# An encoder layer on one core: half of the copies of projected blocks to DRAM issued by SyncE instead of ScalarE

## The chip, the core and the metric

The kernel runs on one core of a Trainium2 chip. The metric is the device time of one execution in microseconds. Three executions of the kernel before took 2831.32, 2824.33 and 2831.23 us, so the median is 2831.23 us.

## What is computed

Two sequences of 1024 tokens, 1024 wide, go through one encoder layer with the same weights, all in float32. Cut to what matters here:

```python
proj = rmsnorm(x) @ w_in                        # qa, ka, va, c_q, c_kv, k_rope
qa, ka = rope(qa), rope(ka)                     # mixer A: 8 heads x 64, three dilated windows
qb = rmsnorm(c_q) @ w_uq                        # mixer B: low-rank queries, keys and values
kv = rmsnorm(c_kv) @ w_ukv
mix = concat(rmsnorm(attn_a), rmsnorm(attn_b)) @ w_o
x = x + mix
x = x + (silu(gate) * val) @ w_down             # behind an up-projection and a width-3 convolution
```

## The kernel before, in words

Every product of the projections is made of three float32r matmuls (hi times hi, hi times lo, lo times hi). So each weight and each activation is split: ScalarE writes the rounded part (`w_hi`, line 951), and VectorE the rest (`w_lo`, line 1360).

The two sequences run one after the other through four phases. The change touches the first, the projections. It makes 54 blocks per sequence, numbered 0 to 53 and put into six slots in turn (block i into slot i % 6). Each is copied from its slot to DRAM, and the attention phases load it from there in another layout.

- **Block stage**, blocks 0 to 29, in two halves of 15 (one for each half of the tokens): two rotary query blocks, four query blocks, four key blocks, one small rotary key block, four value blocks, for mixer B. TensorE makes a block from 3 or 6 matmuls (`lora_block`, line 566), and may run six blocks ahead of VectorE. ScalarE writes a block's hi part into the slot (line 1047 or 1053, the rotary ones at 1074), VectorE the lo part (line 1420, 1422 or 1428). Between the halves ScalarE and VectorE split weight unit 2, and VectorE makes the rotary products of blocks 15 and 16 (lines 1447 to 1453).
- **Query and key stage**, blocks 30 to 45, for mixer A, in eight groups g = 0 to 7 of two blocks, 48 matmuls each. Groups 2u and 2u + 1 use weight unit 2 + u. Group 0 may start when block 25 is finished. VectorE makes the rotary products of a group (lines 1447 to 1453); then ScalarE writes one half of each block (line 1060) and VectorE the other (line 1439). Behind groups 0, 1 and 2 the two engines split units 3, 4 and 5, behind groups 5 and 6 units 6 and 7. TensorE may start group g when the blocks of group g - 2 are finished (line 605).
- **Values stage**, blocks 46 to 53: TensorE waits until all of units 2 to 7 are split (line 613), and then makes one block for each of eight token tiles. ScalarE and VectorE evict a half each (lines 1067 and 1434).

All weight units go through one staging tile, `wst`, of 1 MB. SyncE loads unit u as soon as unit u - 1 has been split (`load_unit`, line 318).

A finished block counts up the semaphore `s_blo`, and a landed copy the semaphore of its slot, `s_sl`. ScalarE issues all copies itself (`write_out`, line 1001): before it writes block i it issues the copy of block i - 2, and then waits until slot i % 6 is free (`slot_free`, line 1038). So the copy of a block stands behind the hi part of the next block in ScalarE's queue.

SyncE's order in this phase: load units 3 to 7, each at its own time (line 381); before unit 7 wait for the copies of blocks up to 37 and issue the 16 loads of the first two head pairs of mixer A (`load_a`, line 342); when block 45 is finished, load the mask (line 388); wait for the last six copies (`blocks_written`, line 337); then load values for mixer A (`load_values_a`, line 351). The next phase starts with the scores of mixer A; its first product of probabilities and values (line 660) waits for those loads.

Of the kernel before, what the change touches and what calls it, by code (L numbers as in the profile page):

```python
# [9 lines left out]
F32 = mybir.dt.float32  # L10
# [3 lines left out]
P = 128  # L14
# [7 lines left out]
ROT = 32  # L22
# [9 lines left out]
RES = 4  # L32
RJ = P // RES
# [3 lines left out]
MASK_W = MASK_RES + 3 * RES * WIN  # L37
# [9 lines left out]
U_C, U_QK, U_V = 2, 4, 2  # L47
U_IN = U_C + U_QK + U_V
# [7 lines left out]
HALF = 512  # L56
B_HALF = 15
B_BLOCKS = 2 * B_HALF
QK_BLOCKS = 4 * U_QK
V0 = B_BLOCKS + QK_BLOCKS  # L60
BLOCKS = V0 + NT
SLOTS = 6
# [17 lines left out]
def encoder_kernel(nc: bass.Bass, x_seqs, g_attn, w_in, g_q, w_uq, g_kv, w_ukv, g_out, w_o, g_ffn,  # L80
                   w_up, conv_wb, w_down, g_final, ident, cos_at, sin_at, cos_bt, sin_bt,
                   cos_b, sin_b, minus_log_count, out):
    with ExitStack() as ctx:
        def place(name, shape, dt, offset_kb):
            return nc.alloc_sbuf_tensor_at(name, shape, dt, offset=BASE + int(offset_kb * 1024))

        def scratch(name, shape):
            return nc.dram_tensor(name, shape, F32, kind="Internal").ap()

        def sem(name):  # L90
            return ctx.enter_context(nc.semaphore(name))
# [57 lines left out]
        d_qa = scratch("d_qa", (2, HEADS * 32, S))  # L149
        d_ka = scratch("d_ka", (2, HEADS * 32, S))  # L150
        d_va = scratch("d_va", (S, WA))
        d_qn = scratch("d_qn", (2, HEADS * HA, S))
        d_qr = scratch("d_qr", (2, 2, HEADS * 16, S))
        d_kn = scratch("d_kn", (2, HEADS * HA, S))
        d_kr = scratch("d_kr", (2, ROT, S))
        d_vb = scratch("d_vb", (HEADS * P, NT * P))
# [4 lines left out]
        logc = place("logc", [P, 2 * S], F32, R_Q + 56)  # L161
# [45 lines left out]
        def bank(i):  # L207
            return pair[i // 2][:, 512 * (i % 2):512 * (i % 2) + 512]
# [13 lines left out]
        s_blk, s_bhi, s_blo = sem("block_product_ready"), sem("block_hi_in_slot"), sem("block_lo_in_slot")  # L222
        s_rm, s_rr = sem("block_rotary_products"), sem("block_rotated")
        s_sl = [sem(f"slot_written_out{i}") for i in range(SLOTS)]
        s_logc = sem("log_count_landed")
# [28 lines left out]
        def await_(eng, semaphore, value):  # L254


            eng.wait_ge(semaphore, value)
            eng.sem_inc(s_passed, 1)  # L258
# [18 lines left out]
        def block_slot(i):  # L277
            return slot[i % SLOTS]

        def v_parts(i):  # L280
            return block_slot(i)[:].rearrange("p a n -> p (a n)").rearrange("p (h x) -> p h x", x=P)
# [3 lines left out]
        def _(sp):  # L285
# [25 lines left out]
            for s in range(N_SEQ):  # L311
# [6 lines left out]
                def load_unit(u):  # L318
                    await_(sp, s_wlo, s * U_ALL + u)
                    sp.dma_start(wst[:], w_in_v[:, :, (u - U_C) * COL:(u - U_C + 1) * COL]).then_inc(s_wst, 16)  # L320
# [16 lines left out]
                def blocks_written(n):  # L337

                    for i in range(n - SLOTS, n):
                        await_(sp, s_sl[i % SLOTS], s * SLOT_SEQ + 16 * (i // SLOTS + 1) + ONE)  # L340

                def load_a(hp):
                    e = hp % 2
                    for a in range(2):
                        rows = slice((2 * hp + a) * 32, (2 * hp + a + 1) * 32)
                        for r in range(2):
                            to = slice(a * HA + r * 32, a * HA + (r + 1) * 32)
                            sp.dma_start(q2[e][to], d_qa[r, rows, :]).then_inc(s_opa[e], 16)
                            sp.dma_start(k2[e][to], d_ka[r, rows, :]).then_inc(s_opa[e], 16)
# [28 lines left out]
                    sp.dma_start(v2[h % 2][:].rearrange("p t c -> p (t c)").bitcast(F32),  # L378
                                 d_v[h * P:(h + 1) * P, :]).then_inc(landed[h % 2], 16)

                for u in range(3, U_IN):
                    load_unit(u)
                    if u == U_QK + 2:
                        blocks_written(B_BLOCKS + 8)
                        load_a(0)
                        load_a(1)
                await_(sp, s_blo, s * BLOCKS + V0)
                sp.dma_start(logc[:, 0:MASK_W], minus_log_count).then_inc(s_logc, 16)
                blocks_written(BLOCKS)
                load_values_a(0)  # L390
                load_values_a(1)
# [521 lines left out]
        def _(act):  # L913
# [43 lines left out]
            for s in range(N_SEQ):  # L957
# [20 lines left out]
                for t in range(NT):  # L978
# [4 lines left out]
                    c = cr[t % 2]  # L983
# [17 lines left out]
                def write_out(i):  # L1001

                    if i < B_BLOCKS:
                        hf, j = i // B_HALF, i % B_HALF
                        tok = slice(hf * HALF, (hf + 1) * HALF)
                        rows = ROT if j == 10 else P
                        if j < 2:
                            d = d_qr[:, j, :, tok]
                        elif j < 10:
                            d = (d_qn if j < 6 else d_kn)[:, (j - 2) % 4 * P:((j - 2) % 4 + 1) * P, tok]  # L1010
                        elif j == 10:
                            d = d_kr[:, :, tok]
                        else:
                            rows, d = None, (d_vb, 4 * hf + j - 11)
                    elif i < V0:
                        j = i - B_BLOCKS
                        u, hf, r = j // 4, j // 2 % 2, j % 2
                        rows = P
                        d = (d_qa, d_ka)[u % 2][r, u // 2 * P:(u // 2 + 1) * P, :]
                        d = d.rearrange("p (r f j) -> p r f j", r=RES, f=2)[:, :, hf, :]  # L1020
                    else:
                        j = i - V0
                        d = d_va.rearrange("(r j) n -> r j n", r=RES)[:, j * RJ:(j + 1) * RJ, :]
                    await_(act, s_blo, s * BLOCKS + i + 1)
                    if i >= V0:
                        act.dma_start(d, block_slot(i)[:, 0, :].bitcast(F32)).then_inc(s_sl[i % SLOTS], 16)
                        return
                    if i >= B_BLOCKS:
                        act.dma_start(d, block_slot(i)[:, 0, :].rearrange("p (r j) -> p r j", r=RES).bitcast(F32)).then_inc(s_sl[i % SLOTS], 16)
                        return  # L1030
                    if rows is None:
                        to = d[0].rearrange("(h p) (t c) -> p h t c", p=P, c=P)[:, :, d[1], :]
                        act.dma_start(to, v_parts(i).bitcast(F32)).then_inc(s_sl[i % SLOTS], 16)
                    else:
                        act.dma_start(d.rearrange("a p n -> p a n"),
                                      block_slot(i)[0:rows].bitcast(F32)).then_inc(s_sl[i % SLOTS], 16)

                def slot_free(i):
                    if i > 1:
                        write_out(i - 2)  # L1040
                    act.wait_ge(s_sl[i % SLOTS], s * SLOT_SEQ + (16 * (i // SLOTS) + ONE))

                def block_hi(i, src, scale, rows=P):

                    slot_free(i)
                    act.wait_ge(s_blk, s * BLOCKS + i + 1)
                    act.mul(block_slot(i)[0:rows, 0, :], src[0:rows, :], scale).then_inc(s_bhi, 1)

                def values_hi(i, src):

                    slot_free(i)
                    act.wait_ge(s_blk, s * BLOCKS + i + 1)
                    act.copy(v_parts(i)[:, :, 0:HA], src.rearrange("p (h x) -> p h x", x=HA)).then_inc(s_bhi, 1)

                def rotary_head(i, k, scale):

                    for r in range(2):
                        slot_free(i + r)
                        act.wait_ge(s_rr, s * (2 * ROPES) + 2 * k + r + 1)
                        act.mul(residues(block_slot(i + r)[:, 0, :].bitcast(F32))[:, 0:2],  # L1060
                                rp[2 * r][:].rearrange("p (t r j) -> p r t j", r=RES, j=RJ)[:, 0:2], scale).then_inc(s_bhi, 1)

                def values_head(i, src):

                    slot_free(i)
                    act.wait_ge(s_blk, s * BLOCKS + i + 1)
                    act.copy(block_slot(i)[:, 0, 0:COL].bitcast(F32), src[:, 0:COL]).then_inc(s_bhi, 1)
# [8 lines left out]
                for hf in range(2):  # L1076
                    i = hf * B_HALF
# [18 lines left out]
                        w_split(6 + v, wst[:], wv_hi[:, :, v * COL:(v + 1) * COL])  # L1096
                for t in range(NT):
                    values_head(V0 + t, bank(t % 4))
                write_out(BLOCKS - 2)
                write_out(BLOCKS - 1)  # L1100
                load_table(ACT.Exp)
                end(act)
# [710 lines left out]
```

## Time and profile before

| | |
|---|---|
| median of three executions | 2831.23 us |
| the profiled execution's own time | 2827.44 us |
| its span in the profile | 2825.7 us |
| mean granted TensorE clock | 0.989 of full |
| block stage, first sequence | about 74 to 112 us |
| query and key stage, first sequence | 111.84 to 200.58 us on TensorE |
| values stage, first sequence | from 200.58 us on TensorE |
| the same stages, second sequence | some 1410 us later |

The profile is that of one execution. Times in its rows count from the start of the span. PE is TensorE, PEld its weight loads, DVE is VectorE, ACT is ScalarE, SP is SyncE; ACTq and SPq are the DMA issues of those two. In a timeline the bracket at the end of a row holds the time that the engine had been idle and what ended it. A DMA share of 1.00 means that all 16 DMA engines were busy throughout. A granted clock of 1.00 is 2.4 GHz, 0.50 is 1.2 GHz.

### The profile page before, as it was taken

What the parts mean: (1) busy time and instruction counts of PE and PEld (TensorE: products, weight loads), DVE (VectorE), ACT (ScalarE), POOL (GpSimd) and SP (SyncE); (2) the same over time, 40 slices, a digit from 0 to 9 for tenths busy, and PEclk for the clock granted to TensorE, in tenths of its full rate; (3) what the DMA queues carried; (4) which work ended last, traced back from release to release, by engine and by line L of the source; (5) the groups of instructions that cost most, each with busy time, mean ns of one, the idle gap of its engine ahead of it and who ended that gap; (6) DMA issues with size and microseconds to landing.
All of it is one profiled execution on the core that took longest, in us unless ns stands there. A gap on an engine that the chain in (4) does not pass through costs nothing. (4 is left out here: it accounts for less than half of the span.)

```text
span 2825.7 us, 42536 instructions
## 1 busy us (share of the span) xinstructions
PE 2733.1 (97%) x16736; PEld 2312.6 (82%) x16736; DVE 1573.2 (56%) x2088; ACT 1054.4 (37%) x1781; POOL 29.5 (1%) x68
## 2 busy tenths in 40 slices
PE   7899999999999999999988999999999999999998
PEld 7686789898888888888786867898988888888887
DVE  5554677854554445454565446778545444444446
ACT  5313667743322222221353146677332222222213
POOL 0000000000000000000000000000000000000000
PEclk9999999999999999999989999999999999999999
DMA  4743633120211111112137435431202111111112
GB/s 162 250 135 91 143 113 71 49 61 23 68 47 50 47 50 46 51 46 66 75 128 253 134 90 143 118 72 42 61 23 68 52 45 52 45 52 45 59 52 82
DMA packets 232839, 230.12 MB, mean 81 GB/s; under 512 B 21520, under 2 KB 195472, under 8 KB 232720
## 3 DMA queue, kind: packets, MB, share of 16 engines
q1 hardware_dynamic: 185872, 185.98, 23.2%
q10 hardware_dynamic: 46848, 42.47, 4.7%
q8 instruction: 85, 1.39, 0.2%
q14 instruction: 34, 0.28, 0.0%
HBM read 177.55 MB, written 50.86 MB: 81 GB/s over the span
## 5 line engine op out<-in xcount | busy, mean ns | idle before, releaser
L504 PE MATMUL pair<-at_hi,wu_hi 128*128 128x512 f32 x1408 | 549.6, 390 | 5.5 <-DVE at_lo L1324 5.2
L504 PE MATMUL pair<-at_lo,wu_hi 128*128 128x512 f32 x1408 | 549.1, 390 | 0.0
L504 PE MATMUL pair<-at_hi,wu_lo 128*128 128x512 f32 x1408 | 549.0, 390 | 0.0
L504 PEld LDWEIGHTS pair<-at_hi,wu_hi 128*128 128x128 f32 x1408 | 265.0, 188 | 62.0 <-DVE at_lo L1324 5.7
L504 PEld LDWEIGHTS pair<-at_hi,wu_lo 128*128 128x128 f32 x1408 | 265.1, 188 | 55.0
L504 PEld LDWEIGHTS pair<-at_lo,wu_hi 128*128 128x128 f32 x1408 | 265.1, 188 | 54.9
L1694 DVE TENSOR_TENSOR x<-pair,x 128x1024 f32<-128x1024 f32 x176 | 215.1, 1223 | 167.2 <-PE pair L504 167.2
L504 PE MATMUL pair<-wd_hi,h_hi 128*128 128x512 f32 x704 | 274.3, 390 | 1.2 <-DVE x L1694 1.2
L504 PE MATMUL pair<-wd_hi,h_lo 128*128 128x512 f32 x704 | 274.0, 389 | 0.0
L504 PE MATMUL pair<-wd_lo,h_hi 128*128 128x512 f32 x704 | 274.0, 389 | 0.0
L1657 DVE SCALAR_TENSOR_TENSOR cv<-pair,cw,cv 128x1023 f32<-128x1023 f32 x42 | 53.9, 1283 | 313.7 <-ACT cv L1238 313.7
L1546 DVE TENSOR_TENSOR pt_lo<-pair,pt_hi 128x512 fp32r<-128x512 f32 x256 | 164.9, 686 | 90.6 <-ACT pt_hi L1141 90.5
L504 PE MATMUL pair<-kb,qb 96*128 96x512 f32 x768 | 208.4, 406 | 0.8 <-ACT prob L1131 0.8
L1204 ACT CAST wd_hi<-ust 128x1024 fp32r<-128x1024 f32 x44 | 44.3, 1052 | 340.6 <-PE pair L504 335.3
L1141 ACT CAST pt_hi<-pair 128x512 fp32r<-128x512 f32 x256 | 137.6, 590 | 88.2 <-PE pair L753 84.6
L1238 ACT ACTIVATE cv<-pair,cw 128x1024 f32<-128x1024 f32 x42 | 50.7, 1206 | 294.6 <-PE pair L504 294.6
L1528 DVE TENSOR_REDUCE mx<-pair 128x1 f32<-128x1024 f32 x128 | 156.4, 1222 | 5.0 <-PE pair L504 5.0
L504 PEld LDWEIGHTS pair<-wd_hi,h_hi 128*128 128x128 f32 x704 | 132.1, 188 | 31.8 <-DVE x L1694 2.6
L504 PEld LDWEIGHTS pair<-wd_hi,h_lo 128*128 128x128 f32 x704 | 132.2, 188 | 27.4
L504 PEld LDWEIGHTS pair<-wd_lo,h_hi 128*128 128x128 f32 x704 | 132.2, 188 | 26.7
L504 PEld LDWEIGHTS pair<-kb,qb 96*128 96x128 f32 x768 | 134.8, 189 | 23.1 <-ACT prob L1131 1.3
L504 PE MATMUL pair<-wo_hi,at_hi 128*128 128x256 f32 x512 | 147.9, 289 | 0.0
(180 smaller groups left out, 4892.4 us busy)
## 6 DMA issues: line engine op xcount, KB each, us to landing
ust<-in_w_up SPq DMA_DIRECT2D x88, 512.0 KB, 3.8
ust<-in_w_down SPq DMA_DIRECT2D x44, 512.0 KB, 4.0
wst<-in_w_in SPq DMA_DIRECT2D x15, 1024.0 KB, 5.4
xt<-in_x_seqs SPq DMA_DIRECT2D x18, 512.0 KB, 3.7
d_qn<-slot ACTq DMA_DIRECT2D x16, 512.0 KB
d_kn<-slot ACTq DMA_DIRECT2D x16, 512.0 KB
d_vb<-slot ACTq DMA_DIRECT2D x16, 512.0 KB
qb<-d_qn SPq DMA_DIRECT2D x16, 512.0 KB, 5.2
```

The lines of the kernel that those rows point to most:

```text
L504: mm = pe.matmul(dst, lhs, rhs, start=(i == 0), stop=(i == n - 1))
L1141: act.copy(pt_hi[t // 2 % 2][:, 4 * hb:4 * hb + 4, t % 2 * P:(t % 2 + 1) * P], bank(4 + hb).rearrange("p (k n) -> p k n", k=4)).then_inc(s ...
L1204: act.copy(dst, ust[slot][:]).then_inc(s_uhi, 1)
L1238: act.activation(dst[:], pair[b % 2][:], ACT.Identity, bias=cw[b][:, 3:4], scale=cw[b][:, 1:2]).then_inc(s_ci, 1)
L1528: dve.tensor_reduce(mx[:, t % 4:t % 4 + 1], pair[t % 2][:], AXX, ALU.min).then_inc(s_max, 1)
L1546: dve.tensor_tensor(pt_lo[t // 2 % 2][dst], bank(4 + hb).rearrange("p (k n) -> p k n", k=4), pt_hi[t // 2 % 2][dst].bitcast(F32), ALU.subt ...
L1657: dve.scalar_tensor_tensor(buf[:, 1:S], u[:, 0:S - 1], cw[b][:, 0:1], buf[:, 1:S], ALU.mult, ALU.add).then_inc(s_c0, 1)
L1694: dve.tensor_tensor(x1[:, t, :], pair[2 + t % 2][:], x1[:, t, :], ALU.add).then_inc(s_ya, 1)
```

## The change

Copies of even blocks are issued by SyncE, those of odd blocks by ScalarE as before. SyncE has a `write_out` of its own, the same as ScalarE's but for the engine, and goes through the even blocks in order, waiting for each to be finished. The loads that SyncE issued at their own times are put at fixed places in that order: unit 3 behind the copy of block 16, unit 4 behind that of block 32, unit 5 behind 34, unit 6 behind 36, unit 7 behind 42; the 16 loads of `load_a` behind 44; the mask behind 46. On ScalarE `slot_free(i)` issues the copy of block i - 2 for odd i alone, and waits for the slot as before.

```diff
@@ -378,14 +378,54 @@
                     sp.dma_start(v2[h % 2][:].rearrange("p t c -> p (t c)").bitcast(F32),
                                  d_v[h * P:(h + 1) * P, :]).then_inc(landed[h % 2], 16)
 
-                for u in range(3, U_IN):
-                    load_unit(u)
-                    if u == U_QK + 2:
+                def write_out(i):
+
+                    if i < B_BLOCKS:
+                        hf, j = i // B_HALF, i % B_HALF
+                        tok = slice(hf * HALF, (hf + 1) * HALF)
+                        rows = ROT if j == 10 else P
+                        if j < 2:
+                            d = d_qr[:, j, :, tok]
+                        elif j < 10:
+                            d = (d_qn if j < 6 else d_kn)[:, (j - 2) % 4 * P:((j - 2) % 4 + 1) * P, tok]
+                        elif j == 10:
+                            d = d_kr[:, :, tok]
+                        else:
+                            rows, d = None, (d_vb, 4 * hf + j - 11)
+                    elif i < V0:
+                        j = i - B_BLOCKS
+                        u, hf, r = j // 4, j // 2 % 2, j % 2
+                        rows = P
+                        d = (d_qa, d_ka)[u % 2][r, u // 2 * P:(u // 2 + 1) * P, :]
+                        d = d.rearrange("p (r f j) -> p r f j", r=RES, f=2)[:, :, hf, :]
+                    else:
+                        j = i - V0
+                        d = d_va.rearrange("(r j) n -> r j n", r=RES)[:, j * RJ:(j + 1) * RJ, :]
+                    await_(sp, s_blo, s * BLOCKS + i + 1)
+                    if i >= V0:
+                        sp.dma_start(d, block_slot(i)[:, 0, :].bitcast(F32)).then_inc(s_sl[i % SLOTS], 16)
+                        return
+                    if i >= B_BLOCKS:
+                        sp.dma_start(d, block_slot(i)[:, 0, :].rearrange("p (r j) -> p r j", r=RES).bitcast(F32)).then_inc(s_sl[i % SLOTS], 16)
+                        return
+                    if rows is None:
+                        to = d[0].rearrange("(h p) (t c) -> p h t c", p=P, c=P)[:, :, d[1], :]
+                        sp.dma_start(to, v_parts(i).bitcast(F32)).then_inc(s_sl[i % SLOTS], 16)
+                    else:
+                        sp.dma_start(d.rearrange("a p n -> p a n"),
+                                      block_slot(i)[0:rows].bitcast(F32)).then_inc(s_sl[i % SLOTS], 16)
+
+                LOADS = {B_HALF + 1: 3, B_BLOCKS + 2: 4, B_BLOCKS + 4: 5, B_BLOCKS + 6: 6, B_BLOCKS + 12: 7}
+                for i in range(0, BLOCKS, 2):
+                    write_out(i)
+                    if i in LOADS:
+                        load_unit(LOADS[i])
+                    if i == B_BLOCKS + 14:
                         blocks_written(B_BLOCKS + 8)
                         load_a(0)
                         load_a(1)
-                await_(sp, s_blo, s * BLOCKS + V0)
-                sp.dma_start(logc[:, 0:MASK_W], minus_log_count).then_inc(s_logc, 16)
+                    if i == V0:
+                        sp.dma_start(logc[:, 0:MASK_W], minus_log_count).then_inc(s_logc, 16)
                 blocks_written(BLOCKS)
                 load_values_a(0)
                 load_values_a(1)
@@ -1036,7 +1076,7 @@
                                       block_slot(i)[0:rows].bitcast(F32)).then_inc(s_sl[i % SLOTS], 16)
 
                 def slot_free(i):
-                    if i > 1:
+                    if i > 1 and i % 2:
                         write_out(i - 2)
                     act.wait_ge(s_sl[i % SLOTS], s * SLOT_SEQ + (16 * (i // SLOTS) + ONE))
 
@@ -1096,7 +1136,6 @@
                         w_split(6 + v, wst[:], wv_hi[:, :, v * COL:(v + 1) * COL])
                 for t in range(NT):
                     values_head(V0 + t, bank(t % 4))
-                write_out(BLOCKS - 2)
                 write_out(BLOCKS - 1)
                 load_table(ACT.Exp)
                 end(act)
```

## Rows read from the trace of the kernel before

**Rows 1.** The page, part 1: busy time, share, instructions of each engine

```profile
PE 2733.1 (97%) x16736; PEld 2312.6 (82%) x16736; DVE 1573.2 (56%) x2088; ACT 1054.4 (37%) x1781; POOL 29.5 (1%) x68
```

**Rows 2.** Block stage: window, length, busy by engine, granted clock, DMA share, GB/s

```profile
78.00:80.00 2.00, 1.76 (x10) 1.04 (x8) 1.40 (x4) 1.50 (x3) 0.00 (x0) 1.00 1.04 380
...
96.00:98.00 2.00, 0.00 (x0) 0.00 (x0) 1.97 (x5) 0.00 (x0) 0.00 (x0) 1.00 0.82 201
...
110.00:112.00 2.00, 0.24 (x2) 0.19 (x2) 1.10 (x2) 0.82 (x2) 0.00 (x0) 1.00 1.03 379
...
120.00:122.00 2.00, 2.00 (x11) 1.65 (x10) 0.00 (x0) 0.00 (x0) 0.00 (x0) 1.00 0.75 210
```

**Rows 3.** ScalarE's timeline, block stage: start, length, engine, line, operation, [idle before]

```profile
82.98 0.60 ACT L1047 ACTIVATE slot<-pair 128x512 fp32r<-128x512 f32 x1 [0.72 <-DVE slot L1420]
83.08 1.12 ACTq L1035 DMA_DIRECT2D d_kn<-slot  x1
84.31 0.60 ACT L1047 ACTIVATE slot<-pair 128x512 fp32r<-128x512 f32 x1 [0.73 <-DVE slot L1420]
...
98.78 0.37 ACTq L1033 DMA_DIRECT2D d_vb<-slot  x1
```

**Rows 4.** TensorE's timeline, second half of the block stage

```profile
100.09 0.80 PE L504 MATMUL pair<-ct_hi,ukv_hi 128*128 128x512 f32 x1 [5.86 <-DVE slot L1422]
...
111.84 0.57 PE L504 MATMUL pair<-at_hi,w_hi 128*128 128x512 f32 x1 [1.76 <-DVE slot L1420]
...
115.56 0.39 PE L504 MATMUL pair<-at_hi,w_hi 128*128 128x512 f32 x1
```

**Rows 5.** SyncE's DMA issues from the block stage to unit 7

```profile
95.56 0.38 SPq L320 DMA_DIRECT2D wst<-in_w_in  x1
...
174.34 0.35 SPq L348 DMA_DIRECT2D q<-d_qa  x1
...
182.66 0.42 SPq L349 DMA_DIRECT2D k<-d_ka  x1
187.87 0.39 SPq L320 DMA_DIRECT2D wst<-in_w_in  x1
```

**Rows 6.** Loads of the tile wst, from issue to landing

```profile
DMA to landing us min/median/max: 4.2/5.4/8.0
```

**Rows 7.** Timelines of VectorE, ScalarE and TensorE, query and key stage

```profile
157.33 0.69 DVE L1447 TENSOR_TENSOR rp<-pair,cos_ta 128x512 f32<-128x512 f32 x1 [2.30 <-PE pair L504]
...
161.09 0.29 DVE L1439 TENSOR_SCALAR slot<-rp 128x256 f32<-128x256 f32 x1
161.81 0.29 DVE L1439 TENSOR_SCALAR slot<-rp 128x256 f32<-128x256 f32 x1 [0.43 <-ACT slot L1060]
...
193.73 0.29 DVE L1439 TENSOR_SCALAR slot<-rp 128x256 f32<-128x256 f32 x1
...
194.32 1.90 ACT L951 CAST wv_hi<-wst 128x2048 fp32r<-128x2048 f32 x1
...
196.25 2.29 DVE L1360 TENSOR_TENSOR wv_lo<-wst,wv_hi 128x2048 fp32r<-128x2048 f32 x1 [1.51 <-ACT wv_hi L951]
...
200.58 0.39 PE L504 MATMUL pair<-wv_hi,at_hi 128*128 128x512 f32 x1
```

**Rows 8.** Timelines and one window around the last copy and the value loads

```profile
239.33 0.42 DVE L1434 COPY slot<-pair 128x256 f32<-128x256 f32 x1 [5.02 <-ACT slot L1067]
...
244.46 1.37 ACTq L1026 DMA_DIRECT2D d_va<-slot  x2
...
253.20 0.37 SPq L354 DMA_DIRECT2D v_res<-d_va  x1
...
262.00:264.00 2.00, 0.00 (x0) 0.00 (x0) 0.13 (x3) 0.00 (x0) 0.00 (x0) 1.00 0.99 278
...
264.05 1.09 PE L660 MATMUL pair<-pt_a,v_res 128*64 128x128 f32 x16 [3.64 <-DMA v_loc<-d_va]
...
1672.41 1.09 PE L660 MATMUL pair<-pt_a,v_res 128*64 128x128 f32 x16 [2.33 <-DMA v_loc<-d_va]
```

## The prediction

> **What bounds the kernel now.** I read part 1 of the page first: TensorE is busy for 97% of the span [rows 1], so a change elsewhere counts only where TensorE stands still or where it makes TensorE stand still. Then the chain of waits and the timelines of the first phase, the only one that the change touches. TensorE stands still there in two places: in the block stage, 5.86 us between the halves and 1.76 us before the query and key stage [rows 4], and then not until the value loads of the next phase, 3.64 and 2.33 us in the two sequences [rows 8]. The query and key stage and the values stage run without a gap: g = 6's first block is finished 32.64 us after g = 3's (193.73 against 161.09 [rows 7]), three groups of 10.88 us, or 0.227 us for each of 48 matmuls.
>
> In the block stage ScalarE's hi part waits for the issue of a copy: 1.12 us for the issue at 83.08, next hi part at 84.31, a period of 1.33 us a block [rows 3]. That looks like a limit of the issuing queue. But an issue takes 0.37 us when little is in flight, at 98.78 [rows 3], and all 16 DMA engines are busy in the windows at 78 and 110 (share 1.04 and 1.03, 380 GB/s [rows 2]). 512 KB at 380 GB/s are 1.38 us, the period. After the last issue of the stage the engines go on till about 122 (0.75 in the last window [rows 2]): there was a backlog. I read the long issues as back-pressure of full engines.
>
> **The change part by part**, for one sequence.
>
> *1. Copies in the block stage.* 15 of the 30 leave ScalarE's queue. Where ScalarE issues only odd copies, hi part (0.60), lo part (about 0.7, the idle time ScalarE shows until VectorE's end [rows 3]), and issue (1.12) still make a loop, but over two blocks. With the engines full it gains only what six slots hold more than now: between nothing and one block period, 1.3 us. I take 0.8, near the upper end, in the first half, where nothing else runs.
> The trace shows the engines full; the Trainium skill (Perfetto Trace Analysis, section DMA Optimizations) says that where descriptor generation is the bottleneck, balancing DMAs across engines that can issue them may help. By that rule the 1.12 us would be the bound and this term a large gain; that is the first rival below.
>
> *2. Unit 3 in the second half.* Its load left at 95.56 [rows 5], in a lull (share 0.82, 201 GB/s from 96 to 98 [rows 2]). Now it stands behind the copy of block 16. TensorE's restart at 100.09 was released by block 15 [rows 4], block 16 is one VectorE operation later, so the load leaves at about 101: 1 MB, 2.76 us at 380 GB/s, in the fullest stretch, and block 18 behind it on SyncE's queue. If both queues get the same share, block 18 lands two loads' worth later, and block 24 needs its slot; TensorE's group 0 waits for block 25. Bounds: nothing (the copy of block 14, that now left ScalarE only at 98.78, goes early and makes room), and 4 us. I take 2.8, one load. Terms 1 and 2: +2.0 (-1.3 to +4.0).
>
> *3. Units 4 and 5.* Unit 4 left as soon as unit 3 was split; now it waits for block 32, the first of g = 1. By g = 3 [rows 7] less two groups, that is finished at 161.09 + 0.29 - 21.76 = 139.62. SyncE issues the copy first (0.4 us, as its issues take [rows 5]); the load leaves at 140.0. A unit lands in 4.2 to 8.0 us, median 5.4 [rows 6]; I take 6.2, as the copy of 256 KB goes out right before it on the same queue. From landing to the end of the split it is 1.93 us to VectorE's start and 2.29 us of its own [rows 7], 4.22 in all: 150.4. VectorE, which works in order, starts the rotary products of g = 2 then and not at 157.33 - 10.88 = 146.45: 4.0 late. Block 34 is finished at 154.5, unit 5's load leaves at 154.9 and is split at 165.3; the rotary products of g = 3 start 8.0 late. Block 37 is finished at 162.1 + 8.0 = 170.1; g = 5 needs it at 200.58 - 32.64 = 167.94. **Stall 2.2 us**. With a landing in 4.2 us there is none, in 5.4 us 0.5, in 8.0 us 5.7; the last would be twice the worst load, and I keep 0 to 4.
> Unit 6 leaves behind block 36, at about 170, and is needed behind g = 5, after 184: covered by 8 us.
>
> *4. Unit 7.* This is the main term. Its load left at 187.87 [rows 5] and was split behind g = 6. Now it stands behind the copy of block 42, the first of that g = 6: 193.73 + 0.29 = 194.02 [rows 7], the load at 194.4, landed at 200.6, split at 204.84. TensorE wants all units at 200.58 [rows 7]. **Stall 4.3 us**, with the landing's bounds 2.3 to 6.1. Any delay from term 3 comes before both and adds to it. Nothing hides it: TensorE has no other work, and the values stage behind it has no gap in which to make it up.
>
> *5. The clock.* Behind a wait of 1.76 us TensorE ran nine matmuls in 3.72 us (111.84 to 115.56 [rows 4]), where 0.227 us each make 2.04: 1.7 us lost, at 1.2 GHz. Behind the wait of 3.64 us at 264 the granted clock had stayed 1.00 up to then [rows 8]. A wait of 4.3 us may go either way: 0 to 1.8, I take 0.8.
>
> *6. What else SyncE carries.* The 16 small loads took from 174.34 to 183.08 [rows 5]; they move behind block 44, to about 210, and hold back the copy of block 46 by up to 9 us. Its slot is wanted by block 52, some 30 us later; the loads themselves are wanted by the scores after 244. Mask likewise. Cost nothing while the values stage lasts eight tiles. A copy on SyncE waits for unit 4 to 7's condition in front of it, which by term 3 is met each time. GpSimd is not in it.
>
> *7. The last copies.* Block 52 is finished at 239.75, but its copy was issued with block 53's, at 244.46 (1.37 us for both), since ScalarE stood before block 53; both landed by 253.20, when the value loads start [rows 8]. Block 53 itself is finished one period of 5.44 us later, 245.19. On SyncE block 52 goes 4.7 us earlier, and block 53 has the engines to itself: a gain between nothing and half of its 8.0 us, cut off by the waits of 3.64 and 2.33 us that it can shorten [rows 8]. I take 2.0.
>
> Sum per sequence: 2.0 + 2.2 + 4.3 + 0.8 - 2.0 = +7.3 us; for two, **+14.6 us**. On the profiled execution's 2827.44 us (span 2825.7 and 1.7 around it) that is 2842; the median of the runs is 3.8 us higher, so 2845.8, and I say 2845. Low ends together: 2 x (-1.3 + 0 + 2.3 + 0 - 2.3) = -2.6; high: 2 x (4 + 4 + 6.1 + 1.8) = +31.8.
>
> **Rivals.**
> *Faster: the issuing queue was the bound.* If two queues move more than the 380 GB/s of [rows 2], the loop of term 1 falls to 0.60 + 0.7 + 0.37 and some 0.2 between them, 1.9 us for two blocks; it decides from the point where that is under the engines' 2.76. Some 19 blocks before group 0 would save 0.38 us each, 7 us a sequence. With the last copies at -2.3, no term 3 and term 4 at 4.0 that is 2 x (-7 - 2.3 + 4) = -10.6: 2820. For it: the period fits the issue. Against: shares over 1.0, and the backlog. Chance 0.07.
> *No change to speak of.* Units land in 5 us or less, so term 3 is nothing and term 4 is 3.1; block stage even; clock stays; -2.0: +2.2, 2833. For it: a median of 5.4 us. Against: it needs both loads fast with a copy ahead of each. Chance 0.22.
> *Slower still: loads stuck among copies.* Units 3 and 7 land in 8 us: 2 x (4 + 4 + 6.1 + 1.8 - 2.0) = +28, 2859. For it: 8.0 us has occurred [rows 6]. Against: only a single copy stands in front of units 4 to 7. Chance 0.13.
> *The change does not do what it says*, SyncE held up by its own loads so that even copies leave later than before: only block 46 would, and it has cover; 0.02, counted with no change.
>
> **How the numbers follow.** The forecast has 0.56. 0.3%, 8.5 us, is about what a measurement of this kernel can tell from no change. Slower: forecast and slower still, 0.69. Same: 0.24. Faster: 0.07. The range leaves out the faster rival and part of the heaviest case: 2831 to 2859.
>
> **What would show it.** In the changed profile: SyncE's issue of unit 7 right behind a copy at about 194 plus the shift so far, ScalarE's split of it waiting for the DMA, and TensorE idle before the values stage by some 4 us (term 4); rotary products of g = 2 and 3 late by 4 and 8 us behind VectorE's `w_lo`, and a short wait before g = 5 (term 3); group 0 later than 111.84 with the DMA share still at 1.03 (terms 1, 2); value loads at less than 8 us after the last block, and the wait at line 660 shorter (term 7). It would be wrong if group 0 started several us earlier, if the GB/s of the block stage rose well over 380, or if TensorE went into the values stage without a wait.

## The result, and the profile after

The changed kernel took 2853.24, 2859.17 and 2857.19 us, a median of 2857.19 against 2831.23: ratio 1.0102, 95% interval 1.0083 to 1.0121. It is slower, as forecast, and just inside the range, but by 26 us where 14.6 were worked out. The profiled execution took 2853.24 us.

Part 1 of the page of the changed kernel:

```profile
PE 2740.6 (96%) x16736; PEld 2316.5 (81%) x16736; DVE 1571.2 (55%) x2088; ACT 1054.6 (37%) x1781; POOL 29.5 (1%) x68
```

The loads of the tile `wst`, from issue to landing:

```profile
DMA to landing us min/median/max: 4.0/6.0/9.8
```

TensorE does the same 16736 matmuls and is busy 7.5 us longer than in [rows 1]: part of the loss is a lower clock (the mean granted clock went from 0.989 to 0.984), and the rest is idle time. The slowest unit load went from 8.0 to 9.8 us [rows 6].

The TensorE timeline shows where it now stands still (the last row is from the second sequence):

```profile
99.83 0.80 PE L544 MATMUL pair<-ct_hi,ukv_hi 128*128 128x512 f32 x1 [5.76 <-DVE slot L1461]
...
110.72 0.80 PE L544 MATMUL pair<-ukv_hi,ct_hi 128*128 128x512 f32 x1 [3.56 <-DVE slot L1459]
...
115.35 0.77 PE L544 MATMUL pair<-at_hi,w_hi 128*128 128x512 f32 x1 [2.98 <-DVE slot L1459]
...
174.27 0.50 PE L544 MATMUL pair<-at_hi,w_hi 128*128 128x512 f32 x1 [1.95 <-DVE slot L1478]
...
212.95 0.80 PE L544 MATMUL pair<-wv_hi,at_hi 128*128 128x512 f32 x1 [4.15 <-DVE wv_lo L1399]
...
1595.56 0.79 PE L544 MATMUL pair<-at_hi,w_hi 128*128 128x512 f32 x1 [3.73 <-DVE slot L1478]
```

The restart between the halves is where it was (100.09 in [rows 4]). Group 0 starts at 115.35 instead of 111.84. Three waits are new: 3.56 us inside the block stage, which is part of group 0's delay, 1.95 us before g = 5, and 4.15 us before the values stage (with `wv_lo` as what ended it). All return in the second sequence (3.38, 3.73 and 4.29 us).

SyncE's issues show the cause of each: every unit load now stands right behind a copy.

```profile
100.47 0.36 SPq L415 DMA_DIRECT2D d_qr<-slot  x1
100.94 0.76 SPq L320 DMA_DIRECT2D wst<-in_w_in  x1
...
144.56 0.58 SPq L320 DMA_DIRECT2D wst<-in_w_in  x1
...
159.41 0.57 SPq L320 DMA_DIRECT2D wst<-in_w_in  x1
...
202.16 0.51 SPq L409 DMA_DIRECT2D d_ka<-slot  x1
202.78 0.59 SPq L320 DMA_DIRECT2D wst<-in_w_in  x1
...
265.06 0.39 SPq L354 DMA_DIRECT2D v_res<-d_va  x1
```

Unit 3 left at 95.56 and unit 7 at 187.87 before [rows 5]; now 100.94 and 202.78. ScalarE waits for the landing of three of these loads, and in the block stage for slots (the last row is unit 5 in the second sequence):

```profile
104.13 1.22 ACT L1087 ACTIVATE slot<-pair 128x512 fp32r<-128x512 f32 x2 [0.81 <-PE pair L544]
105.56 0.37 ACTq L1075 DMA_DIRECT2D d_kn<-slot  x1
109.34 0.60 ACT L1087 ACTIVATE slot<-pair 128x512 fp32r<-128x512 f32 x1 [3.99 <-DMA d_qn<-slot]
113.30 0.60 ACT L1087 ACTIVATE slot<-pair 128x512 fp32r<-128x512 f32 x1 [3.36 <-DMA d_qn<-slot]
...
150.48 1.91 ACT L991 CAST w_hi<-wst 128x2048 fp32r<-128x2048 f32 x1 [6.14 <-DMA wst<-in_w_in]
165.31 1.91 ACT L991 CAST w_hi<-wst 128x2048 fp32r<-128x2048 f32 x1 [6.23 <-DMA wst<-in_w_in]
208.67 1.90 ACT L991 CAST wv_hi<-wst 128x2048 fp32r<-128x2048 f32 x1 [6.21 <-DMA wst<-in_w_in]
...
1586.59 1.91 ACT L991 CAST w_hi<-wst 128x2048 fp32r<-128x2048 f32 x1 [7.57 <-DMA wst<-in_w_in]
```

Units 4, 5 and 7 landed in 5.9 us each (150.48 - 144.56 and so on); in the second sequence unit 5 took 7.5. ScalarE's issue takes 0.37 us where it took 1.12 in the full block stage [rows 3]; but the hi parts now stand for a slot whose copy has not landed: up to 1.42 us in the first half, 3.99 and 3.36 us here, for the copies of block 17 (issued by ScalarE) and block 18 (issued by SyncE). The windows of the block stage (columns as in [rows 2]) show the DMA engines:

```profile
78.00:80.00 2.00, 1.88 (x10) 1.05 (x8) 1.85 (x4) 1.55 (x4) 0.00 (x0) 1.00 1.03 380
98.00:100.00 2.00, 0.17 (x1) 0.17 (x1) 1.84 (x4) 1.23 (x2) 0.00 (x0) 0.50 0.48 140
102.00:104.00 2.00, 2.00 (x7) 1.56 (x7) 1.40 (x3) 1.09 (x2) 0.00 (x0) 0.70 1.00 278
104.00:106.00 2.00, 2.00 (x11) 1.32 (x10) 1.40 (x3) 1.20 (x2) 0.00 (x0) 1.00 0.96 271
110.00:112.00 2.00, 1.28 (x3) 0.83 (x3) 0.67 (x1) 0.00 (x0) 0.00 (x0) 0.51 1.06 410
```

With two issuing queues the first half moves the same 380 GB/s at the same share (1.04 in [rows 2]). The lull at 98 is left empty, and while unit 3 loads among the copies, from 102 to 106, the engines are about as busy but move only 271 to 278 GB/s. VectorE shows what arrives of all this: the rotary products of g = 2 and 3, and the first and last block of the values stage.

```profile
154.63 0.68 DVE L1486 TENSOR_TENSOR rp<-pair,cos_ta 128x512 f32<-128x512 f32 x1
...
169.46 0.68 DVE L1486 TENSOR_TENSOR rp<-pair,cos_ta 128x512 f32<-128x512 f32 x1
...
220.51 0.42 DVE L1473 COPY slot<-pair 128x256 f32<-128x256 f32 x1 [2.94 <-ACT slot L1107]
...
258.59 0.43 DVE L1473 COPY slot<-pair 128x256 f32<-128x256 f32 x1 [5.01 <-ACT slot L1107]
```

From the values stage's first matmul to that first block are 220.51 - 212.95 = 7.56 us; in the kernel before they were 206.68 - 200.58 = 6.10. Its first and last block:

```profile
206.68 0.42 DVE L1434 COPY slot<-pair 128x256 f32<-128x256 f32 x1 [1.06 <-ACT slot L1067]
...
244.77 0.42 DVE L1434 COPY slot<-pair 128x256 f32<-128x256 f32 x1 [5.01 <-ACT slot L1067]
```

The matmuls are the same, so 1.46 us went to the clock behind the wait. The same subtraction at each stage gives, in us per sequence (the clock is what a stretch of the same work, counted from its first matmul, takes longer than before; group 0 of the second sequence is counted from the restart between the halves):

| step of the prediction | forecast | first sequence | second |
|---|---|---|---|
| 1 and 2, group 0 later | +2.0 | +3.5 | +3.6 |
| 3, wait before g = 5 | +2.2 | +1.95 | +3.73 |
| 4, wait before the values stage | +4.3 | +4.15 | +4.29 |
| 5, clock in group 0, in g = 5, behind the values wait | +0.8 | +0.71 +1.73 +1.46 | +1.06 +2.97 +1.76 |
| 7, from the last block to the second head pair's row sums in mixer A, on VectorE | -2.0 | -1.5 | -0.8 |
| sum | +7.3 | +12.0 | +16.6 |

Those sums make 28.6; 25.8 is the difference of the spans (2851.5 and 2825.7). The rest, 2.8 us, went between: from those row sums of the first sequence to the rotary products between the halves of the second, where only 15 copies are changed. That stretch took 1227.1 us in the kernel before, 1224.2 in the changed one, 1222.0 and 1226.9 in two of the experiments below. It varies and is given to no part.

### The profile page after: what moved, and what is told of

Its sections match the earlier page's. It is cut to its first block and busy times, and to the rows that moved or that the text cites. A ratio compares the mean times of both kernels' runs of the same rounds, so it can differ in the third digit from the quotient of the medians.

```text
span 2851.5 us, 42534 instructions
## 1 busy us (share of the span) xinstructions
PE 2740.6 (96%) x16736; PEld 2316.5 (81%) x16736; DVE 1571.2 (55%) x2088; ACT 1054.6 (37%) x1781; POOL 29.5 (1%) x68
```

## The experiments

The theory: little was gained by a second queue, because the DMA engines were full; the loss comes from the places of the loads, late and behind a copy, and from the clock behind each new wait. The rival: SyncE's copies themselves cost something (issue, contention, slots). Ratios are to the kernel before on the same chip.

**All loads earlier.** The change stays; each load goes behind the even copy just ahead of its own, two blocks earlier, about where it left before.

```diff
-LOADS = {B_HALF + 1: 3, B_BLOCKS + 2: 4, B_BLOCKS + 4: 5, B_BLOCKS + 6: 6, B_BLOCKS + 12: 7}
+LOADS = {B_HALF - 1: 3, B_BLOCKS: 4, B_BLOCKS + 2: 5, B_BLOCKS + 4: 6, B_BLOCKS + 10: 7}
```

> The change as it is, but each weight unit's load stands one even copy earlier in SyncE's order (units 3, 4, 5, 6, 7 behind the copies of blocks 14, 30, 32, 34, 40), so that it can leave when it left in the kernel before. Theory (the late places of the loads are the whole cost): TensorE starts group 0 at 110 to 112 us (111.84 before, 115.35 with the change), has no wait before g = 5, and enters the values stage at 199 to 201 us (200.58 before, 212.95 with the change) without a wait; the value loads still start earlier, 3 us a sequence; total 2822 to 2830. Rival (copies on a second queue disturb the first one, or the loads, by themselves): group 0 at 114 or later and a total above 2840. Rival of the prediction (issuing was the bound): group 0 at 106 or earlier.

Median 2823.67 us, ratio 0.9990 (0.9980 to 0.9999). TensorE's timeline at group 0 and at the values stage:

```profile
111.34 0.47 PE L544 MATMUL pair<-at_hi,w_hi 128*128 128x512 f32 x1 [2.07 <-DVE slot L1459]
...
200.06 0.39 PE L544 MATMUL pair<-wv_hi,at_hi 128*128 128x512 f32 x1
```

Group 0 is 0.5 us before [rows 4], the wait before the values stage is gone, and so is that before g = 5. Between the two ratios lie 1.12 points, no less than the whole loss of 1.02: it all hangs on the places of the loads, and a gain of a tenth of a per cent is left, its interval ending just short of none. The rival falls, and so does the faster rival of the prediction. Kernels reach this phase up to 1.5 us apart, so group 0 is best counted from VectorE's first rotary product of the phase, ahead of every copy: 111.34 - 70.68 = 40.66 us here and 111.84 - 70.97 = 40.87 before, and 40.66 against 42.21 in the second sequence. With the loads out of the way, two queues bring group 0 forward by 0.2 and 1.55 us, not 7.

**The late places alone.** The kernel before, all copies on ScalarE; SyncE waits for the even blocks and issues the loads where the change has them, with no copy in front.

```diff
+LOADS = {B_HALF + 1: 3, B_BLOCKS + 2: 4, B_BLOCKS + 4: 5, B_BLOCKS + 6: 6, B_BLOCKS + 12: 7}
+for i in range(0, BLOCKS, 2):
+    await_(sp, s_blo, s * BLOCKS + i + 1)
+    if i in LOADS:
+        load_unit(LOADS[i])
...
```

> The kernel before, all copies on ScalarE, but SyncE waits for the even blocks in order and issues its loads at the places of the change. Theory (places alone): a wait before g = 5 of 0.5 to 2 us, a wait before the values stage of 3.5 to 4.3 us; group 0 between 112 and 115; value loads at the time of before; total 2848 to 2856. Rival (the copies in front of the loads on SyncE's queue make the cost): both waits under 1 us, total below 2838.

Median 2843.94, ratio 1.0069 (1.0052 to 1.0086), lower than I expected. TensorE's timeline:

```profile
111.92 0.50 PE L507 MATMUL pair<-ukv_hi,ct_hi 128*128 128x512 f32 x1 [2.36 <-DVE slot L1423]
...
114.87 0.76 PE L507 MATMUL pair<-at_hi,w_hi 128*128 128x512 f32 x1 [1.99 <-DVE slot L1423]
...
208.50 0.79 PE L507 MATMUL pair<-wv_hi,at_hi 128*128 128x512 f32 x1 [3.37 <-DVE wv_lo L1363]
```

Group 0 is nearly as late as in the change (115.35), the wait before the values stage 0.8 us shorter, and the wait before g = 5 is down to 0.4 us in both sequences. Against the whole change's 1.0102, waiting for the block is the larger part, 0.69%, and what SyncE's copies add, above all the copy just ahead of a load, the smaller. (This kernel has no early copy of block 52, so it lacks the gain of term 7 too.) Without a copy ahead, units 4, 5 and 7 landed in 5.4 to 5.8 us and not 5.8 to 7.5. Units 4 and 5 were still late: the rotary products of g = 2 and 3 came 13.99 and 14.14 us behind those of the group before, and not 10.88, but that stopped TensorE hardly at all. Unit 3 landed in 10.4 and 10.2 us here, with no copy ahead of it on its queue, so its slow landing comes from its place among the copies.

**One place at a time.** Three kernels, each the change with one entry (or two) moved to the place that it has in the first experiment.

```diff
-B_HALF + 1: 3
+B_HALF - 1: 3
```

> The change, but unit 3's load stands behind the copy of block 14 and not 16; the other loads as in the change. Theory (unit 3 among the copies delays group 0): group 0 at 110 to 112 us and not 115.35; the waits before g = 5 and the values stage stay at about 2 and 4 us; total 8 us less than the change, 2849 or so. Rival (two queues of copies delay each other): group 0 stays at 114 to 116, total within 3 us of the change.

Median 2843.68, ratio 1.0065 (1.0048 to 1.0081): unit 3 is worth 0.37%. Group 0 starts at 111.62, while the waits before g = 5 (2.30 and 3.70 us) and before the values stage (4.20 and 4.17) stay.

```diff
-B_BLOCKS + 12: 7
+B_BLOCKS + 10: 7
```

> The change, but unit 7's load stands behind the copy of block 40 and not 42; the other loads as in the change. Theory with the clock: no wait before the values stage (4.15 us with the change), and the matmuls of its first tile at full clock, which the change loses 1.5 us on: 5.6 us a sequence, total 11 us less than the change, 2846. If the clock is not part of it: 4.2 us a sequence, 2849. If the wait only moves elsewhere: no change in total.

Median 2842.13, ratio 1.0054 (1.0037 to 1.0070): unit 7 is worth 0.48%. TensorE and VectorE, first of the values stage:

```profile
205.86 0.39 PE L544 MATMUL pair<-wv_hi,at_hi 128*128 128x512 f32 x1
...
211.96 0.42 DVE L1473 COPY slot<-pair 128x256 f32<-128x256 f32 x1 [1.06 <-ACT slot L1107]
```

No wait, and 6.10 us to the first block in both sequences: without the wait the clock isn't lost either.

```diff
-B_BLOCKS + 2: 4, B_BLOCKS + 4: 5
+B_BLOCKS: 4, B_BLOCKS + 2: 5
```

> The change, but the loads of units 4 and 5 stand behind the copies of blocks 30 and 32 and not 32 and 34; units 3, 6 and 7 as in the change. Theory: the rotary products of g = 2 and g = 3 come 10.9 us apart as in the kernel before (14.8 with the change), no wait before g = 5 (1.95 and 3.73 us in the two sequences with the change), and g = 5 at full clock (1.7 us lost with the change); the wait before the values stage stays at 4.2. Total 8 to 10 us less than the change: a ratio of 1.0065 to the kernel before. Rival (the wait before g = 5 only hides the one before the values stage, which grows in its place): ratio 1.009 or more.

Median 2845.92, ratio 1.0067 (1.0051 to 1.0082): 0.35%. The rotary products follow every 10.88 us with no wait before g = 5. The wait before the values stage stays (4.21 and 4.20 us), and behind it the first block takes 8.97 and 8.92 us, 2.9 and 2.8 more than without a wait. The three parts add up to 0.37 + 0.48 + 0.35 = 1.20%, against 1.12% for all loads together; each has an interval of some 0.25 either way.

**The copy of block 52 alone.** The kernel before; SyncE issues that one copy, ScalarE the other 53.

```diff
+i = BLOCKS - 2
+await_(sp, s_blo, s * BLOCKS + i + 1)
+sp.dma_start(d_va..., block_slot(i)[:, 0, :].bitcast(F32)).then_inc(s_sl[i % SLOTS], 16)
...
-write_out(BLOCKS - 2)
```

> The kernel before, with one copy moved: that of block 52, the last but one, is issued by SyncE when the block is finished; all else as before. Theory (term 7 of the prediction by itself): the value loads start 6.5 us after the eviction of the last block and not 8.4, the wait at the first product with values falls from 3.64 and 2.33 us to 1.7 and 0.4; total 4 us less than before, ratio 0.9986. Rival (the wait is set by the value loads themselves, or the time is given back by the pipeline behind it): loads earlier, total within 1 us of before.

Median 2821.86, ratio 0.9988 (0.9979 to 0.9997). VectorE's and SyncE's timelines, last block and first value load:

```profile
242.21 0.42 DVE L1437 COPY slot<-pair 128x256 f32<-128x256 f32 x1 [5.01 <-ACT slot L1071]
...
248.69 0.38 SPq L354 DMA_DIRECT2D v_res<-d_va  x1
```

6.48 us from one to the other, where the kernel before took 253.20 - 244.77 = 8.43 and the changed one 265.06 - 258.59 = 6.47. So this one copy carries the whole of term 7, as an event. What arrives of it is less than I expected: TensorE's first product of probabilities and values came 2.16 us sooner behind the last block in the first sequence, without a wait, but only 0.44 us sooner in the second, still behind a wait of 1.90 us and not 0.4. There the value loads took longer (11.15 us from the first issue to that product, 9.52 before), so in part the rival holds. The ratio agrees with that of the first experiment, which splits all copies: the other 26 copies on SyncE earn nothing in the total that these runs can tell. These two are the versions that beat both kernels, by a tenth of a per cent; the runs don't tell them apart.

**Filling the waits.** The change, with matmuls that write a free bank of PSUM and change no result, ahead of the wait: 18 before the values stage, and in a second kernel 8 more before g = 5. If the loss behind a wait is the clock, it must go, though the wait's end stays where it was.

```diff
+in_slot(B_BLOCKS)
+for k in range(18):
+    pe.matmul(bank(0), at_hi[:, k % NK, 0:P], at_hi[:, k % NK, 0:HALF], start=True, stop=True)
 pe.wait_ge(s_wlo, s * U_ALL + U_IN)
```

> The change, with 18 matmuls of 128 x 512 more on TensorE ahead of the values stage, into a bank that its first tile writes afresh; at 0.227 us each they fill 4.1 us of the wait of 4.15 and 4.29. They change no result. Theory (the granted clock falls because TensorE stands still): the values stage starts where it does in the change, within 0.3 us; from its first matmul to the eviction of its first tile it takes 6.1 us, as in the kernel before, and not 7.56 and 7.86; total 3 us less than the change, ratio 1.009. Rival (the slow stretch has another cause): 7.5 us again.

> As the run with the 18 matmuls, and 8 more ahead of group 5 (1.8 us of a wait of 1.95 and 3.73). Theory: in the first sequence g = 5 takes 11.15 us from its start to its rotary products, as before, and not 12.88; the second sequence, where half the wait is left open, may still lose clock; total 2 to 3 us less than with the 18 alone. Rival: g = 5 takes 12.9 us in both.

The first: 2843.28, ratio 1.0058 (1.0043 to 1.0074). TensorE and VectorE:

```profile
207.28 4.24 PE L655 MATMUL pair<-at_hi 128*128 128x512 f32 x18
211.69 0.50 PE L544 MATMUL pair<-wv_hi,at_hi 128*128 128x512 f32 x1 [0.17 <-DVE wv_lo L1402]
...
217.93 0.42 DVE L1476 COPY slot<-pair 128x256 f32<-128x256 f32 x1 [1.61 <-ACT slot L1110]
```

6.24 us to the first block (6.23 in the second sequence), where the change took 7.56 and 7.86. The rows thus show 1.3 and 1.6 us won, 0.1% in all; the ratio fell by 0.44%, with an interval of some 0.24 either way. What else is in that is open: between the two traces, the stretch between the sequences is 2.9 us shorter and the second sequence up to its values stage 2.6 us, and no experiment has separated these.

The second: 2839.93, ratio 1.0051 (1.0035 to 1.0066). TensorE and VectorE at g = 5:

```profile
171.16 1.98 PE L648 MATMUL pair<-at_hi 128*128 128x512 f32 x8
173.30 0.50 PE L544 MATMUL pair<-at_hi,w_hi 128*128 128x512 f32 x1 [0.17 <-DVE slot L1485]
...
184.59 0.69 DVE L1493 TENSOR_TENSOR rp<-pair,cos_ta 128x512 f32<-128x512 f32 x1 [6.54 <-PE pair L544]
```

From the group's first matmul to its rotary products are 11.29 us, against 187.15 - 174.27 = 12.88 in the change and 11.15 before. That looks like the theory, but it doesn't show it: in the trace of the change again, below, the same stretch takes 11.30 us behind an unfilled wait of 2.14 us. In the second sequence the 8 matmuls cover half of the wait (1.97 us are left) and 12.9 us remain, the same as with unit 7 early behind the unfilled wait of 3.86 us. So for g = 5 the filling is not decided.

For the values stage it is. This kernel has 6.23 and 6.28 us to the first block. Ten unfilled waits of 3.19 to 4.34 us before that stage, in five kernels, are followed by 7.56 to 9.09 us; the four filled ones by 6.23 to 6.28; and where there was no wait it is 6.10 every time. The granted clock says the same: in the kernel with the 18 matmuls it is 1.00 from the start of the stage. There, the loss behind the wait is the clock, and it comes from TensorE standing still.

**The change again**, unedited.

> The changed kernel once more, unedited, beside the kernel before in the same job as the other experiments had. By the parts: unit 3 early, units 4 and 5 early and unit 7 early saved 0.37, 0.35 and 0.48 per cent of a ratio of 1.0102, and all together 1.12. If these add up and the first ratio holds, 1.009 to 1.011. If the first ratio was high by chance (the stretches at half clock fall differently in each execution), 1.007 to 1.009, and each part is worth 0.1 per cent less. In the trace, whatever the ratio: group 0 at 114 to 116 us, a wait of 1.9 to 2.3 us before g = 5 and of 4.1 to 4.3 before the values stage in the first sequence.

Median 2855.77, ratio 1.0111 (1.0090 to 1.0133), with waits of 2.14 and 3.78 us before g = 5 and of 4.15 and 4.34 before the values stage. Group 0 started at 113.68 us, just ahead of what I expected, in a trace that reached this phase 1.5 us sooner. The size stands. The parts are differences of two ratios, and this run was on another chip than the experiments, so they hold as far as the ratio is the same on both.

What does not stand is the clock behind the shorter waits. TensorE and VectorE at g = 5:

```profile
172.19 0.50 PE L544 MATMUL pair<-at_hi,w_hi 128*128 128x512 f32 x1 [2.14 <-DVE slot L1478]
...
183.49 0.69 DVE L1486 TENSOR_TENSOR rp<-pair,cos_ta 128x512 f32<-128x512 f32 x1 [6.55 <-PE pair L544]
```

The same kernel, a slightly longer wait, and 11.30 us instead of 12.88: nearly nothing was lost. The kernel with one copy moved shows the same at group 0:

```profile
110.87 0.47 PE L508 MATMUL pair<-at_hi,w_hi 128*128 128x512 f32 x1 [1.80 <-DVE slot L1423]
...
122.14 0.69 DVE L1450 TENSOR_TENSOR rp<-pair,cos_ta 128x512 f32<-128x512 f32 x1 [5.82 <-PE pair L508]
```

It takes 11.27 us behind a wait of 1.80 us, where the kernel before took 124.69 - 111.84 = 12.85 behind 1.76. Behind a wait of about 2 us the clock was lost in some executions and kept in others.

## Why the prediction was right in direction and half too small

**The reading of the bound was right.** The 1.12 us of an issue were back-pressure: issues fell to 0.37 us, and the engines moved 380 GB/s as before. (It overlooked a wait of 2.44 us for ScalarE at the start of mixer A, at 249.07 in the trace before; it is much the same in every kernel.) The faster rival, and the rule of the Trainium skill that it went with (Perfetto Trace Analysis, section DMA Optimizations: balancing DMAs over the engines that can issue them where descriptor generation is the bottleneck), did not apply, because it was not the bottleneck here.

**Term 4** (unit 7) was 4.3 and came as 4.15 and 4.29, by the chain as forecast: copy, load, landing in 5.9 us for the 6.2 taken, the split. **Term 3** was right in its mechanism and in the first sequence: g = 2 late by 154.63 - 146.45 - 4.22 = 3.96 us, where 4.22 is the shift that g = 0 and 1 already had, for 4.0 forecast; g = 3 by 7.9 for 8.0; the wait 1.95 for 2.2. In the second sequence it was 3.73, near the upper bound of 4, because unit 5 landed in 7.5 us there and not 5.8. **Term 6** cost nothing, as costed: nothing waits for `load_a`, the mask or block 46's copy. **Term 7** was right as an event, with value loads 1.96 us earlier against the last block; of that, 1.5 and 0.8 us arrived, since the second sequence had a wait of only 2.33 us to shorten.

**Terms 1 and 2** were +2.0 and measured +3.5 and +3.6. Of the 3.5, 0.5 us is there ahead of the first copy, as the phase's first rotary product shows. Before:

```profile
70.97 0.68 DVE L1447 TENSOR_TENSOR rp<-pair,cos_tb 128x512 f32<-128x512 f32 x1
...
95.39 0.68 DVE L1447 TENSOR_TENSOR rp<-pair,cos_tb 128x512 f32<-128x512 f32 x1
```

With the change:

```profile
71.46 0.68 DVE L1486 TENSOR_TENSOR rp<-pair,cos_tb 128x512 f32<-128x512 f32 x1
...
95.13 0.68 DVE L1486 TENSOR_TENSOR rp<-pair,cos_tb 128x512 f32<-128x512 f32 x1
```

From one to the other, the first half of the stage took 23.67 us instead of 24.42. That is term 1: a gain of 0.75 us for 0.8 forecast in the first sequence, but only 0.16 in the second (25.54 against 25.70). In the first sequence every traced kernel with split copies took 23.61 to 23.70, and those with all copies of the stage on ScalarE 24.41 to 24.42. Term 2, the load, was mis-sized: from the restart to group 0 it cost 3.8 and 3.6 us and not 2.8. An estimate accounts for it: 1 MB at 380 GB/s is 2.76 us, and four microseconds at some 275 GB/s instead of 380 (102 to 106) lose another 1.1. The load took 9.8 us to land, and the lull that it used before is now empty.

**Term 5 is the step that failed**, the mis-sized term: "0 to 1.8, I take 0.8". I priced the clock for one wait only, and took the wait at 264 [rows 8], behind which it stayed 1.00, as a sign that it might cost nothing. In this trace it was lost behind all three waits: 3.9 us in the first sequence, 5.8 in the second. In the trace of the change again it was 2.0 and 4.8, so the size is partly the execution's luck, but both are far above 0.8. The two sums make 28.6 us, 14.0 more than the 14.6 forecast: of these, term 5 makes 3.1 + 5.0 = 8.1, terms 1 and 2 make 3.1 (with the 0.5 us from ahead of them), term 7 1.7, and the waits of terms 3 and 4 together 1.1. What a wait costs here is therefore not its length alone but that plus what the engine then runs slowly.

The third rival, *slower still*, gives 2859, within 2 us of the measured time, but by a way that was not taken: it has unit 7 landing in 8 us and TensorE waiting 6.1 us for it, and unit 7 landed in 5.9 and the wait was 4.15. That it comes so near is luck: the clock, not a slow load of unit 7, made up the difference.

## What to carry to other kernels

Here, a long DMA issue beside full DMA engines (share 1.04) was back-pressure, and a second issuing queue moved the wait from the issue to the buffer; look at the DMA share before taking the issue for the bound. Look first at what else the receiving queue carries: a load put in order behind a copy was late by the wait for the copied block, and it was paid in the engine that needs the load, not in the queue. Price each new wait of TensorE on a dense path at its length and at the clock behind it, at every place and not just the longest: before the values stage, waits of 3 to 4 us cost 1.5 to 3.0 us of clock each time; elsewhere, waits of about 2 us cost nothing or some 1.7.

## What the runs showed of the hardware that I had not expected

The clock behind a wait. Here TensorE's first window behind the 4.15 us before the values stage, of the changed kernel (columns as in [rows 2]):

```profile
214.00:216.00 2.00, 2.00 (x7) 1.57 (x6) 1.97 (x5) 0.00 (x0) 0.00 (x0) 0.54 0.00 0
```

It is busy without a gap at 0.54 of the clock, the lower level for most of the two microseconds. The same wait of about 4.2 us cost 1.46 and 1.76 us in the change, 2.9 and 2.8 in the kernel with units 4 and 5 early, and 3.0 and 1.7 in that with unit 3 early; 0.1 to 0.2 was left of it where matmuls filled it. What decides between 1.5 and 3.0 stays open, and so does what decides behind a wait of 2 us. A third case: behind the wait of 2.4 us at the start of mixer A the clock was lost in some traces (the window at 264 below, of the changed kernel) and kept in others; and it was kept behind the 3.64 us at 264 in the kernel before. At mixer A a lost clock cost little. In the traces with block 52's copy early, the first product of values came 17.1 to 17.5 us behind the last block where the clock was lost, with no wait to speak of, and 16.8 to 17.7 us where it was kept, at the end of a wait of 1.2 to 2.0 us for the value loads.

```profile
264.00:266.00 2.00, 2.00 (x16) 1.57 (x8) 1.41 (x4) 0.78 (x3) 0.00 (x0) 0.50 0.08 27
```

The DMA engines, all busy, moved 380 GB/s of copies, 271 to 278 with a unit load among them, and 410 of copies from both queues afterwards: a share of 1.00 does not say how much is moved.
